# Unread products in TensorE's waits, and another end of the experts' stages

## The chip, the cores and the metric

One core of a Trainium2 chip runs the whole program. The metric is the device time of one execution in microseconds (us), the median of three runs.

## The reference, cut to what matters

Four residual blocks follow one another on 256 tokens of width 1024: two with a mixer and a convolutional feed-forward part, then two with an attention or retention mixer and a mixture of experts. All of it is in float32. Around the change this is computed:

```python
h = x
for layer in range(DEPTH):                              # even layer: delta rule + dilated attention
    mix = even_mixer(...) if layer % 2 == 0 else odd_mixer(...)
    h = layer_norm(DEEPNORM_ALPHA * h + mix, ...)
    ffn = conv_ffn(h, ...)
    h = layer_norm(DEEPNORM_ALPHA * h + ffn, ...)
...
# second block, twice: mixer, then experts; the experts' sum is weighted, gated, added to ALPHA * x,
# and normalised again
```

## The kernel before

The tokens stand in two halves of 128 partitions (h = 0, 1) and x in two column halves (c = 0, 1) of 512. Eight stages follow one another, numbered n = 0 to 7: mixers are even numbers, feed-forward parts are 1 and 3, experts are 5 and 7. Each stage begins by turning the normalised x by TensorE and ends with a norm on VectorE. In an experts' stage a routing part chooses the tokens, a gather product collects those of each pair of experts (q), gate, up and down products follow, and a scatter product adds the pair's result to four PSUM banks, one for each h and c, which stay open over all pairs. Weights are streamed into a ring of slots in a fixed order. After pair 8 a branch on a flag decides whether some further pairs are needed; in these runs it is not taken.

Of the kernel before, what the change touches and what calls it, by code (L numbers as in the profile page):

```python
# [10 lines left out]
ALU = mybir.AluOpType  # L11
ACT = mybir.ActivationFunctionType
X = mybir.AxisListType.X
ALPHA = 4 ** 0.25
# [208 lines left out]
def all_loads():  # L223

    out = [("we", 6), ("we", 7), ("we", 8), ("wev",), ("wev2",)] + [("we", j) for j in range(6)]
    out += [("ada", k // 6, k % 6) for k in range(12)] + [("woe", 0), ("woe", 1)]

    def ffn(l):
        return [("wu", l, j) for j in range(11)] + [("wd", l, j) for j in range(5)] + [("wdl", l)]

    out += ffn(0)
    ada = [("ada", 2 + k // 6, k % 6) for k in range(12)]
    out += [("wo", 0), ("wo", 1), ("wo", 2), ("wov", 0), ("wo", 3)] + ada[:2] + [("wov", 1)] + ada[2:]
    out += [("woo", 0), ("woo", 1)] + ffn(1)

    one, two = moe_loads(0, 0, 12), moe_loads(1, 0, 12)
    out += [("ws", j) for j in (0, 4, 1, 2, 5, 3)] + one[:3] + [("wso", 0), ("wso", 1)] + one[3:]
    out += [("wr", j) for j in range(6)] + [("wrv", 0), ("wrv", 1), ("wrv", 2), ("wrv", 3), ("wr", 6), ("wr", 7)]
    out += two[:2] + [("wro", j) for j in range(4)] + two[2:]
    return out  # L240
# [12 lines left out]

ELSEWHERE = {("wov", 1): 2, ("ada", 2, 2): 0}

# [114 lines left out]
def emit(nc, ctx, ins, out):  # L370
# [81 lines left out]

    ident = K("ident")
    x = xs[:, :].rearrange("p (t n) -> p t n", t=2)
    xT = xTs[:, :].rearrange("p (k n) -> p k n", k=8)
# [203 lines left out]
    def tensor():  # L659
        def bank(*key, ring=R8):  # L660
            ap, before = ps.take(key, ring)
            if before is not None:
                t.wait_ge(*ps.emptied(before))
            return ap

        mm = t.matmul

        def tr(o, i):
# [13 lines left out]

        def x_transposed(n):
            for h in range(2):
                turn_x(n, h)

        def xT_ready(n, h=1):
# [219 lines left out]

        def even():
            first_tiles(0, ("we", 6), "qb")
            t.wait_ge(*PAR)  # L910
# [365 lines left out]
        def moe(l):  # L1276
            n, m = 5 + 2 * l, M[l]
            x_transposed(n)
            o = pat["rw"][0]
# [13 lines left out]
            for h in range(2):  # L1293
                r = mm(b[:, 16 * h:16 * h + 16], m.hd[:, h * 128:h * 128 + 128], fold16, True, True)
            r.then_inc(s_pe, t.did("rt", n))
            gate_row(1 + 2 * l, m.gk, a)
            sl = m.qs[:, 0:32]
            t.wait_ge(*v("sl", n))
# [114 lines left out]

            def scatter(q):
                t.wait_ge(*v("y", n, q))
                t.wait_ge(*a("pt", n, q))
                for h in range(2):
                    for c in range(2):
                        if q == 0:
                            bank("acc", n, 2 * h + c, ring=(2 * h + c,))  # L1420
                        for s_, part in enumerate((m.yh, m.yl)):
                            r = mm(acc[2 * h + c], m.pt[q % 2][:, 128 * h:128 * h + 128], part[:, c * 512:c * 512 + 512],
                                   q == 0 and s_ == 0, q in (8, 11) and s_ == 1)
                    r.then_inc(s_pe, t.did("scat", n, q, h))

            def span(lo, hi):
                for q in range(lo, hi):
                    gate_up(q)
                    if q > lo:
                        scatter(q - 1)  # L1430
                    turn(q)
                    if q + 1 < hi:
                        if GROUP[q + 1][1] == 0:
                            gather(GROUP[q + 1][0])
                        way_back(q + 1)
                    down_q(q)

            first_gather()
            way_back(0)
            span(0, 9)  # L1440

            t.wait_ge(*v("eids", n, 6))
            flag = t.e.value_load(m.eids[0:1, 7:8], min_val=0, max_val=1)
            scatter(8)
            seen, had = dict(t.seen), t.n
            with t.e.If(flag > 0):
                gather(GROUP[9][0])
                way_back(9)
                span(9, 12)
                scatter(11)  # L1450
            with t.e.Else():
                t.e.wait_ge(s_pe, had)
                t.e.sem_inc(s_pe, t.n - had)
            t.seen = seen
            for i in range(4):
                t.note("dn", n, "half", i // 2, i % 2)
            t.note("pre", n)

        def ret():
            first_tiles(6, ("wr", 0), "pr", Q.xT)  # L1460
            for i in range(20):
# [53 lines left out]
    def vector():  # L1515
# [89 lines left out]

        def statistics(h, c):
            v.own()
            v.e.bn_stats(small[:, 560 + 12 * h + 6 * c:566 + 12 * h + 6 * c], x[:, h, c * 512:c * 512 + 512]).then_inc(s_dve, v.did())  # L1608

# [5 lines left out]

        def normal(n, h):
            v.wait_ge(*g("rstd", n, h))
            for c in range(2):
                xx = x[:, h, c * 512:c * 512 + 512]
                ts(xx, xx, small[:, 600 + 4 * h:601 + 4 * h], small[:, 603 + 4 * h:604 + 4 * h], ALU.subtract, ALU.mult) \  # L1620
                    .then_inc(s_dve, v.did("ln", n, h, c))
            v.note("ln", n, h)

        def norm(n, src, gated):

            v.note("pre", n)
            for h in range(2):
                for c in range(2):
                    v.wait_ge(*t("dn", n, "half", h, c))
                    if (n, h) != (5, 1):  # L1630
                        residual(n, src, gated, h, c)
                    statistics(h, c)
                variance(n, h)
                if (n, h) == (5, 0):

                    v.wait_ge(*t("dn", n, "half", 1, 1))
                    for c in range(2):
                        residual(n, src, gated, 1, c)
                normal(n, h)

        def last_norm(n, src):

            v.note("pre", n)
            v.wait_ge(*t("dn", n, "half", 1, 1))
            for c in range(2):
                residual(n, src, False, 0, c)
            for c in range(2):
                residual(n, src, False, 1, c)
            for c in range(2):
                statistics(0, c)  # L1650
            variance(n, 0)
            v.wait_ge(s_row, 256)
            gain, bias = lnp[:, 0:1024], lnp[:, 1024:2048]
            stt(x[:, 0, :], x[:, 0, :], small[:, 600:601], gain, ALU.subtract, ALU.mult).then_inc(s_dve, v.did())
            v.wait_ge(*g("rstd", n, 0))
# [3 lines left out]
            for c in range(2):  # L1659
                xx, cc = x[:, 1, c * 512:c * 512 + 512], slice(c * 512, c * 512 + 512)  # L1660
                stt(xx, xx, small[:, 604:605], gain[:, cc], ALU.add, ALU.mult).then_inc(s_dve, v.did())
                stt(xx, xx, small[:, 607:608], bias[:, cc], ALU.mult, ALU.add).then_inc(s_dve, v.did("out", 1 + c))
# [41 lines left out]
        def even():  # L1704
# [67 lines left out]
            for u, k in GDN:  # L1772
                if u is None:
                    if k == 0:
                        for i in range(4):
                            v.wait_ge(*a("gdDT", i))
# [361 lines left out]
        def moe(l):  # L2138
# [3 lines left out]
            for f, k in ((fold16, 4), (m.fold, 2)):  # L2142
                red(f, ident.rearrange("p (a j) -> p j a", a=k)[:, 0:f.shape[1], :], ALU.add).then_inc(s_dve, v.did("fold", n))
            x_transposed(n, cols)

# [108 lines left out]
            def span(lo, hi):  # L2254
                for j in range(lo, hi):
# [26 lines left out]
                    for c in range(2):  # L2282
# [3 lines left out]
                            .then_inc(s_dve, v.did("free", "y", n, j, c))  # L2286
                    v.note("y", n, j)
                    if j < 7:
# [18 lines left out]
            if l == 0:  # L2307
                norm(n, lambda i: psum[:, i, :], False)
            else:
                last_norm(n, lambda i: psum[:, i, :])  # L2310

# [122 lines left out]
    def scalar():  # L2434
# [567 lines left out]
        spare = kc[:, 1024:2048]  # L3002
        a.wait_ge(*v("sum", 7, 1))
        act(spare, x[:, 1, :], ACT.Copy, accum_out=small[:, 608:609]).then_inc(s_act, a.did())
        act(small[:, 604:605], small[:, 608:609], ACT.Copy, scale=-1.0 / 1024).then_inc(s_act, a.did("mean", 7))
        act(spare, x[:, 1, :], ACT.Square, bias=small[:, 604:605], accum_out=small[:, 609:610]).then_inc(s_act, a.did())
        act(small[:, 606:607], small[:, 609:610], ACT.Identity, scale=1.0 / 1024, bias=epsc[1e-5]).then_inc(s_act, a.did("var", 7))
# [12 lines left out]
    def gpsimd():  # L3020
# [102 lines left out]

        g.memset(ones[:, :], 1.0).then_inc(s_pool, g.did())
        g.memset(neg1[:, :], -1.0).then_inc(s_pool, g.did())
# [264 lines left out]
```

## Time and profile before

| what | value |
|---|---|
| median of three runs | 1854.35 us (1853.68 to 1856.28) |
| the profiled execution | 1848.91 us, span 1847.2 us |
| mean granted TensorE clock | 0.971 of full speed |
| PE busy | 1729.3 us (94%) |
| DVE busy | 962.7 us (52%) |
| ACT busy | 655.4 us (35%) |
| TensorE's wait for the normalised x, all stages | 19.9 us in 5 waits, longest 7.0 us |
| TensorE's wait for one load of the modulation weights | 2.7 us |
| both low parts of the last pair's result, on VectorE | 1.45 us |

PE is TensorE, DVE is VectorE, ACT is ScalarE, POOL is GpSimd. PEq is the sequencer of TensorE. The granted clock is a share of 2.4 GHz: 1.00 is 2.4 GHz and 0.50 is 1.2 GHz. A matmul's end is modelled, so a busy PE is not one at its peak. Shares of busy time are averages over stages with different limits.

### The profile page before, as it was taken

The numbers are of one execution on the slowest core, as the hardware profiler recorded it, in microseconds if no ns is written. First come the engines' busy times: TensorE is split into PE (matmuls) and PEld (weight loads), VectorE is DVE, ScalarE is ACT, GpSimd is POOL, SyncE is SP. The second block draws the span as 40 slices with busy tenths as digits, with TensorE's granted clock in tenths as the row PEclk, the third lists the DMA queues.
The fourth block names the chain that finished last, engine by engine and source line by source line (L and its number), as shares of the span: only waits on it lengthen the run. The fifth ranks groups of instructions, "written<-read, shape, count | busy, mean of one in ns | idle before, by whom it ended". The sixth has DMA issues, their size and how long they took to land. (4 is left out here: it accounts for less than half of the span.)

```text
span 1847.2 us, 25549 instructions
## 1 busy us (share of the span) xinstructions
PE 1729.3 (94%) x10304; PEld 1278.5 (69%) x10304; DVE 962.7 (52%) x1789; ACT 655.4 (35%) x1102; POOL 229.1 (12%) x217
## 2 busy tenths in 40 slices
PE   7999999999999989999999979999899999899986
PEld 7787876699887644999888754443499897544433
DVE  1185653688541554787456653232267767433323
ACT  1026223467530324666346431111144464311101
POOL 0000000164111130353003202000000200100000
PEclk9999999999999989999999989999989999899998
DMA  7422187446434485455334649999834555799994
GB/s 295 155 92 92 65 307 268 169 163 228 171 137 159 183 358 210 170 216 189 139 144 183 241 187 420 420 420 420 343 133 149 198 205 199 311 420 420 420 420 178
DMA packets 51851, 443.02 MB, mean 240 GB/s; under 512 B 5900, under 2 KB 6160, under 8 KB 9104
## 3 DMA queue, kind: packets, MB, share of 16 engines
q1 hardware_dynamic: 47664, 426.79, 59.1%
q0 software_dynamic: 2480, 8.92, 1.4%
q10 hardware_dynamic: 1584, 5.61, 0.8%
q8 instruction: 84, 1.38, 0.3%
q14 instruction: 39, 0.32, 0.0%
HBM read 440.25 MB, written 1.05 MB: 239 GB/s over the span
## 5 line engine op out<-in xcount | busy, mean ns | idle before, releaser
L82 PE MATMUL ps<-ringx,arena 128*64 128x512 f32 x1056 | 276.9, 594 | 11.2 <-DMA ringx<-in_mu 4.1
L88 ACT ACTIVATE arena<-ps 128x384 f32<-128x384 f32 (+5 forms) x233 | 101.6, 436 | 500.2 <-PE ps L82 305.7
L82 PE MATMUL ps<-xsplit_f,wsplit_f 128*128 128x256 f32 x2112 | 258.6, 286 | 4.1 <-ACT xsplit_f L88 4.1
L82 PEld LDWEIGHTS ps<-xsplit_f,wsplit_f 128*128 128x128 f32 x2112 | 258.2, 195 | 4.7 <-ACT xsplit_f L88 4.7
L82 PE MATMUL ps<-ring,arena 128*64 128x512 f32 (+1 forms) x704 | 228.4, 597 | 8.1 <-DMA ring<-in_mu 7.8
L91 DVE TENSOR_TENSOR wsplit_f<-ring,wsplit_f 128x1024 fp32r<-128x1024 f32 x132 | 180.6, 1372 | 70.3 <-ACT wsplit_f L88 70.3
L82 PEld LDWEIGHTS ps<-ringx,arena 128*64 128x64 f32 x1056 | 88.9, 137 | 174.6 <-issue 154.1
L82 PE MATMUL ps<-xTs,ring 128*128 128x256 f32 (+1 forms) x960 | 188.8, 356 | 5.7 <-DVE arena L91 3.8
L82 PEld LDWEIGHTS ps<-xTs,ring 128*128 128x128 f32 x960 | 163.4, 194 | 27.8 <-issue 5.8
L88 ACT ACTIVATE wsplit_f<-ring 128x1024 fp32r<-128x1024 f32 x132 | 138.2, 1051 | 57.8 <-PE ps L82 56.5
L91 DVE TENSOR_TENSOR ringlo<-ring,ringhi 128x1024 fp32r<-128x1024 f32 x88 | 120.4, 1384 | 59.0 <-ACT ringhi L88 58.7
L82 PEld LDWEIGHTS ps<-ring,arena 128*64 128x64 f32 (+1 forms) x704 | 79.8, 147 | 101.9 <-issue 86.1
L82 PE MATMUL ps<-arena 128*128 128x128 f32 (+5 forms) x1128 | 137.6, 298 | 4.2 <-DVE arena L91 1.8
L91 POOL TENSOR_TENSOR small<-small,half 128x1 f32<-128x1 f32 x16 | 8.9, 559 | 1047.0 <-DVE small L95 1046.5
L91 DVE TENSOR_TENSOR arena<-arena,ps 128x384 f32<-128x384 f32 (+2 forms) x74 | 42.9, 579 | 180.6 <-PE ps L82 166.2
L82 PEld LDWEIGHTS ps<-arena 128*128 128x128 f32 (+2 forms) x1128 | 124.1, 186 | 15.6 <-DVE arena L91 3.5
L99 DVE SCALAR_TENSOR_TENSOR arena<-ps,cp_sb,arena 128x255 f32<-128x255 f32 (+2 forms) x230 | 110.8, 482 | 44.7 <-ACT arena L88 33.3
L82 PE MATMUL ps<-wsplit_f,gsplit 128*128 128x512 f32 x528 | 120.1, 389 | 0.0
L82 PEld LDWEIGHTS ps<-wsplit_f,gsplit 128*128 128x128 f32 x528 | 99.0, 188 | 20.5
L88 ACT ACTIVATE ringhi<-ring 128x1024 fp32r<-128x1024 f32 x88 | 91.6, 1052 | 53.6 <-PE ps L82 44.9
L91 POOL TENSOR_TENSOR arena<-arena 128x256 f32<-128x256 f32 (+1 forms) x58 | 78.3, 1350 | 198.7 <-DVE arena L91 112.5
L82 PE MATMUL ps<-xth,ringhi 128*128 128x256 f32 x320 | 94.9, 296 | 1.9 <-DVE ringlo L91 1.4
(186 smaller groups left out, 2417.6 us busy)
## 6 DMA issues: line engine op xcount, KB each, us to landing
ring<-in_ada SPq DMA_DIRECT2D x24, 2048.0 KB, 8.3
ring<-in_wu SPq DMA_DIRECT2D x22, 2048.0 KB, 8.1
ringx<-in_mg SPq DMA_DIRECT2D x44, 1024.0 KB, 21.8
ringx<-in_mu SPq DMA_DIRECT2D x44, 1024.0 KB, 24.9
ringx<-in_md SPq DMA_DIRECT2D x44, 1024.0 KB, 26.1
ring<-in_md SPq DMA_DIRECT2D x24, 1024.0 KB, 25.6
ring<-in_mg SPq DMA_DIRECT2D x24, 1024.0 KB, 21.4
ring<-in_mu SPq DMA_DIRECT2D x24, 1024.0 KB, 24.1
```

Of the source, the lines that this page charges most:

```text
L82: return self.e.matmul(o, l, r, start=start, stop=stop, skip_group_check=True)
L88: return self.e.activation(o, i, f, **k)
L91: return self.e.tensor_tensor(o, a, b, op)
L99: return self.e.scalar_tensor_tensor(out=o, in0=a, scalar=s, in1=b, op0=op0, op1=op1)
```

## The change

1. `warm` issues TensorE products into the next PSUM bank, whose result nobody reads: at the program's beginning, between and after the transposes of a stage's x, in the experts' routing, ahead of the first gather, ahead of the last scatter and at the start of the retention stage.
2. The branch after pair 8 is taken ahead of pair 8's scatter, and both ways contain that scatter.
3. A scatter does the column half c = 0 for both token halves first, and waits for that column half alone. The last one signals each of the four banks by itself.
4. ALPHA x is added to the four banks by a TensorE product with ALPHA times the identity, during pairs 2 to 5. VectorE's additions at the end are gone; statistics, normalisation and ScalarE's sums of the last stage read PSUM.
5. Two orders change: one load of the weights moves behind a neighbour and two loads swap slots; and in the delta rule one loop of four runs 1, 2, 3, 0.

```diff
-    out += [("wo", 0), ("wo", 1), ("wo", 2), ("wov", 0), ("wo", 3)] + ada[:2] + [("wov", 1)] + ada[2:]
+    out += [("wo", 0), ("wo", 1), ("wo", 2), ("wov", 0), ("wo", 3)] + ada[:3] + [("wov", 1)] + ada[3:]
...
-ELSEWHERE = {("wov", 1): 2, ("ada", 2, 2): 0}
+ELSEWHERE = {("ada", 2, 2): 2, ("wov", 1): 0}
...
+    idle = kc[:, kat["rot"][0]:kat["rot"][0] + 256]
...
-            if before is not None:
+            if before is not None and before[0] != "warm":
                 t.wait_ge(*ps.emptied(before))
...
+        def warm(count, w=None, ring=R8):
+
+            b = bank("warm", t.n, ring=ring)
+            ps.turn[ring] -= 1
+            for _ in range(count):
+                if w is None:
+                    mm(b[:, 0:256], ident, idle, True, True)
+                else:
+                    mm(b[:, 0:128], w, w, True, True)
...
-        def x_transposed(n):
+        def x_transposed(n, between=(2, 2)):
             for h in range(2):
                 turn_x(n, h)
+                if between[h]:
+                    warm(between[h])
...
         def even():
+            t.wait_ge(*g("ones"))
+            warm(28, ones[:, :])
             first_tiles(0, ("we", 6), "qb")
...
-            x_transposed(n)
+            x_transposed(n, (6, 0))
...
             r.then_inc(s_pe, t.did("rt", n))
+            warm(3)
             gate_row(1 + 2 * l, m.gk, a)
+            warm(2, ring=(0, 1, 2, 3))
...
-            def scatter(q):
-                t.wait_ge(*v("y", n, q))
+            def scatter(q, end=False):
                 t.wait_ge(*a("pt", n, q))
-                for h in range(2):
-                    for c in range(2):
+                for c in range(2):
+                    t.wait_ge(*v("y", n, q, c))
+                    for h in range(2):
...
+                        if end:
+                            r.then_inc(s_pe, t.did("dn", n, "half", h, c))
+                    if not end:
+                        r.then_inc(s_pe, t.did("scat", n, q, c))
+
+            def residual(i):
+
+                t.wait_ge(*v("alpha"))
+                t.wait_ge(*g("gx", n))
+                mm(acc[i], K("exch"), x[:, i // 2, (i % 2) * 512:(i % 2) * 512 + 512], False, False)
...
+                    if 2 <= q < 6:
+                        residual(q - 2)
...
+            warm(3, ring=MOE_BANKS)
             first_gather()
             way_back(0)
             span(0, 9)
+            warm(2, ring=MOE_BANKS)
...
-            scatter(8)
             seen, had = dict(t.seen), t.n
             with t.e.If(flag > 0):
+                scatter(8)
                 gather(GROUP[9][0])
                 way_back(9)
                 span(9, 12)
-                scatter(11)
+                scatter(11, True)
             with t.e.Else():
+
                 t.e.wait_ge(s_pe, had)
-                t.e.sem_inc(s_pe, t.n - had)
+                t.e.sem_inc(s_pe, t.n - had - 4)
+                t.seen, t.n = dict(seen), t.n - 4
+                scatter(8, True)
...
         def ret():
+            warm(4, ring=MOE_BANKS)
...
+        def experts_norm(n):
+
+            v.note("pre", n)
+            for c in range(2):
+                v.wait_ge(*t("dn", n, "half", 0, c))
+                statistics(0, c, psum[:, c, :])
+            variance(n, 0)
+
+            v.wait_ge(*t("dn", n, "half", 1, 0))
+            statistics(1, 0, psum[:, 2, :])
+            normal(n, 0, psum)
+            v.wait_ge(*t("dn", n, "half", 1, 1))
+            statistics(1, 1, psum[:, 3, :])
+            variance(n, 1)
+            normal(n, 1, psum)
+
+        def last_norm(n):
+
+            v.note("pre", n)
             for c in range(2):
-                residual(n, src, False, 0, c)
-            for c in range(2):
-                residual(n, src, False, 1, c)
-            for c in range(2):
-                statistics(0, c)
+                v.wait_ge(*t("dn", n, "half", 0, c))
+                statistics(0, c, psum[:, c, :])
             variance(n, 0)
...
-                        for i in range(4):
+
+                        for i in (1, 2, 3, 0):
...
+            if l == 0:
+
+                ts(K("exch"), ident, ALPHA, None, ALU.mult).then_inc(s_dve, v.did("alpha"))
...
-        a.wait_ge(*v("sum", 7, 1))
-        act(spare, x[:, 1, :], ACT.Copy, accum_out=small[:, 608:609]).then_inc(s_act, a.did())
+        a.wait_ge(*t("dn", 7, "half", 1, 1))
+        last = psum[:, 2:4, :].rearrange("p a n -> p (a n)")
+        act(spare, last, ACT.Copy, accum_out=small[:, 608:609]).then_inc(s_act, a.did())
```

## Rows read from the trace of the kernel before

**Rows 1.** Timeline, last stage's end: start us, us, engine, line, what; idle before, releaser.
```profile
1831.59 0.63 PE L82 MATMUL ps<-ylo,way 128*128 128x512 f32 x1
...
1833.55 2.85 DVE L99 SCALAR_TENSOR_TENSOR xs<-xs,ps 128x512 f32<-128x512 f32 x4 [3.97 <-PEq L1453]
```

**Rows 2.** Timeline, end of the first experts' stage.
```profile
1336.16 0.69 DVE L99 SCALAR_TENSOR_TENSOR xs<-xs,ps 128x512 f32<-128x512 f32 x1 [4.53 <-PEq L1453]
...
1341.61 1.97 PE L85 MATMUL ps<-kc_sb,xs 128*128 128x128 f32 x8 [7.02 <-DVE xs L96]
```

**Rows 3.** Windows: feed-forward start, routing, experts' body; busy us, PEclk, DMA share, GB/s.
```profile
core 0: us, PE busy (x) PEld busy (x) DVE busy (x) ACT busy (x) POOL busy (x), PEclk, DMA share, GB/s
...
740.00:744.00 4.00, 2.54 (x11) 2.57 (x12) 2.34 (x7) 3.59 (x9) 0.00 (x0) 0.50 1.04 442
...
1584.00:1588.00 4.00, 2.50 (x13) 2.27 (x12) 2.69 (x15) 2.08 (x3) 0.00 (x0) 0.50 1.01 418
...
1616.00:1800.00 184.00, 176.03 (x864) 76.00 (x859) 58.83 (x189) 24.43 (x51) 4.57 (x4) 1.00 1.01 420
```

More of the change, by code:

```diff
@@ L1422, in scatter @@
                             r = mm(acc[2 * h + c], m.pt[q % 2][:, 128 * h:128 * h + 128], part[:, c * 512:c * 512 + 512],
-                                   q == 0 and s_ == 0, q in (8, 11) and s_ == 1)
-                    r.then_inc(s_pe, t.did("scat", n, q, h))
+                                   q == 0 and s_ == 0, end and s_ == 1)
+                        if end:
[6 more added lines that the diff above has]
+                mm(acc[i], K("exch"), x[:, i // 2, (i % 2) * 512:(i % 2) * 512 + 512], False, False)
             def span(lo, hi):
@@ L1449, in moe @@
                 span(9, 12)
-                scatter(11)
+                scatter(11, True)
             with t.e.Else():
                 t.e.wait_ge(s_pe, had)
-                t.e.sem_inc(s_pe, t.n - had)
+                t.e.sem_inc(s_pe, t.n - had - 4)
+                t.seen, t.n = dict(seen), t.n - 4
+                scatter(8, True)
             t.seen = seen
-            for i in range(4):
-                t.note("dn", n, "half", i // 2, i % 2)
             t.note("pre", n)
         def ret():
+            warm(4, ring=MOE_BANKS)
             first_tiles(6, ("wr", 0), "pr", Q.xT)
@@ L1604, in residual, with statistics @@
                 v.note("free", *key_of(n, 2 * h + c))
-        def statistics(h, c):
+        def statistics(h, c, src=None):
             v.own()
-            v.e.bn_stats(small[:, 560 + 12 * h + 6 * c:566 + 12 * h + 6 * c], x[:, h, c * 512:c * 512 + 512]).then_inc(s_dve, v.did())
+            v.e.bn_stats(small[:, 560 + 12 * h + 6 * c:566 + 12 * h + 6 * c], x[:, h, c * 512:c * 512 + 512] if src is None else src) \
+                .then_inc(s_dve, v.did())
         def variance(n, h):
@@ L1614, in variance, with normal @@
             ts(small[:, 602 + 4 * h:603 + 4 * h], mv[:, 1:2], 1e-5, None, ALU.add).then_inc(s_dve, v.did("var", n, h))
-        def normal(n, h):
+        def normal(n, h, sums=None):
             v.wait_ge(*g("rstd", n, h))
@@ L1619, in normal @@
                 xx = x[:, h, c * 512:c * 512 + 512]
-                ts(xx, xx, small[:, 600 + 4 * h:601 + 4 * h], small[:, 603 + 4 * h:604 + 4 * h], ALU.subtract, ALU.mult) \
+                ts(xx, xx if sums is None else sums[:, 2 * h + c, :], small[:, 600 + 4 * h:601 + 4 * h], small[:, 603 + 4 * h:604 + 4 * h], ALU.subtract, ALU.mult) \
                     .then_inc(s_dve, v.did("ln", n, h, c))
+                if sums is not None:
+                    v.note("free", *key_of(n, 2 * h + c))
             v.note("ln", n, h)
@@ L1629, in norm @@
                     v.wait_ge(*t("dn", n, "half", h, c))
-                    if (n, h) != (5, 1):
-                        residual(n, src, gated, h, c)
+                    residual(n, src, gated, h, c)
                     statistics(h, c)
                 variance(n, h)
-                if (n, h) == (5, 0):
-                    v.wait_ge(*t("dn", n, "half", 1, 1))
-                    for c in range(2):
-                        residual(n, src, gated, 1, c)
                 normal(n, h)
-        def last_norm(n, src):
+        def experts_norm(n):
             v.note("pre", n)
-            v.wait_ge(*t("dn", n, "half", 1, 1))
-            for c in range(2):
-                residual(n, src, False, 0, c)
-            for c in range(2):
-                residual(n, src, False, 1, c)
-            for c in range(2):
-                statistics(0, c)
+            for c in range(2):
[5 more added lines that the diff above has]
+            normal(n, 0, psum)
+            v.wait_ge(*t("dn", n, "half", 1, 1))
+            statistics(1, 1, psum[:, 3, :])
[3 more added lines that the diff above has]
+            v.note("pre", n)
+            for c in range(2):
+                v.wait_ge(*t("dn", n, "half", 0, c))
+                statistics(0, c, psum[:, c, :])
             variance(n, 0)
@@ L1653, in last_norm @@
             gain, bias = lnp[:, 0:1024], lnp[:, 1024:2048]
-            stt(x[:, 0, :], x[:, 0, :], small[:, 600:601], gain, ALU.subtract, ALU.mult).then_inc(s_dve, v.did())
+            stt(x[:, 0, :], psum[:, 0:2, :].rearrange("p a n -> p (a n)"), small[:, 600:601], gain, ALU.subtract, ALU.mult).then_inc(s_dve, v.did())
             v.wait_ge(*g("rstd", n, 0))
@@ L1660, in last_norm @@
                 xx, cc = x[:, 1, c * 512:c * 512 + 512], slice(c * 512, c * 512 + 512)
-                stt(xx, xx, small[:, 604:605], gain[:, cc], ALU.add, ALU.mult).then_inc(s_dve, v.did())
+                v.wait_ge(*t("dn", n, "half", 1, c))
+                stt(xx, psum[:, 2 + c, :], small[:, 604:605], gain[:, cc], ALU.add, ALU.mult).then_inc(s_dve, v.did())
                 stt(xx, xx, small[:, 607:608], bias[:, cc], ALU.mult, ALU.add).then_inc(s_dve, v.did("out", 1 + c))
@@ L1774, in even @@
                     if k == 0:
-                        for i in range(4):
+                        for i in (1, 2, 3, 0):
                             v.wait_ge(*a("gdDT", i))
@@ L2286, in span @@
                             .then_inc(s_dve, v.did("free", "y", n, j, c))
-                    v.note("y", n, j)
+                        v.note("y", n, j, c)
                     if j < 7:
@@ L2307, in moe @@
             if l == 0:
-                norm(n, lambda i: psum[:, i, :], False)
+                experts_norm(n)
             else:
-                last_norm(n, lambda i: psum[:, i, :])
+                last_norm(n)
         def ret():
@@ L3002, in scalar @@
         spare = kc[:, 1024:2048]
-        a.wait_ge(*v("sum", 7, 1))
-        act(spare, x[:, 1, :], ACT.Copy, accum_out=small[:, 608:609]).then_inc(s_act, a.did())
+        a.wait_ge(*t("dn", 7, "half", 1, 1))
+        last = psum[:, 2:4, :].rearrange("p a n -> p (a n)")
+        act(spare, last, ACT.Copy, accum_out=small[:, 608:609]).then_inc(s_act, a.did())
         act(small[:, 604:605], small[:, 608:609], ACT.Copy, scale=-1.0 / 1024).then_inc(s_act, a.did("mean", 7))
-        act(spare, x[:, 1, :], ACT.Square, bias=small[:, 604:605], accum_out=small[:, 609:610]).then_inc(s_act, a.did())
+        act(spare, last, ACT.Square, bias=small[:, 604:605], accum_out=small[:, 609:610]).then_inc(s_act, a.did())
         act(small[:, 606:607], small[:, 609:610], ACT.Identity, scale=1.0 / 1024, bias=epsc[1e-5]).then_inc(s_act, a.did("var", 7))
@@ L3122, in plain @@
             norm(n)
-        g.memset(ones[:, :], 1.0).then_inc(s_pool, g.did())
+        g.memset(ones[:, :], 1.0).then_inc(s_pool, g.did("ones"))
         g.memset(neg1[:, :], -1.0).then_inc(s_pool, g.did())
```

## Prediction

> Two things bound the kernel where the change acts. In the body of the experts' stages the weights do: the DMA engines are full at 420 GB/s [rows 3], so products added there (ALPHA x on TensorE) should be free, and time gained there is worth nothing. At the stages' ends and beginnings a chain through TensorE, VectorE and GpSimd decides, and there a microsecond is a microsecond.
>
> Last stage's end: the last scatter product ends at 1832.22 us, and VectorE starts at 1833.55, released by TensorE's sequencer, which had the branch to take; then come 2.85 us of additions of ALPHA x [rows 1]. Both leave the path: 1.3 + 2.85 us. Statistics read PSUM while the other half is still scattered, about 1 us, and the scatter starts up to 0.7 us earlier, half of the 1.45 us for both low parts. Sum: 5.5 us.
>
> First experts' stage: the same gap stands ahead of 1336.16, and TensorE idles 7.02 us before the transposes at 1341.61 [rows 2]. Without branch, additions and the early addition for the other half I expect some 2.5 us of idling: 4.5 us, and 0.7 from the scatter.
>
> Clock: the feed-forward stage's beginning and the experts' routing run at 0.50 of the clock, which is 1.2 GHz, after such idling [rows 3]. If the unread products hold 2.4 GHz, half of TensorE's busy time there comes back: the 2.54 of 4 us and 2.50 of 4 us in the two rows give 1.2 us each; over two feed-forward starts, two routings and the retention stage's start I put 7 us, discounted to 5.5. They stand in waits, so most cost nothing. The two changes of order: 1.5 us, from single waits.
>
> Sum: 5.5 + 5.2 + 5.5 + 1.5 = 17.7 us, so 1836.5 us, range 1827 to 1845.
>
> The strongest way to the other side: the unread products outlast their waits and delay each stage's first real products while the jump ahead of the scatter exposes its fetch, eating the gains and adding 5 us, 1859 us. Chances: faster 0.93, same 0.04, slower 0.03.

## The result

The changed kernel took 1825.02 us (median of four runs, 1817.71 to 1827.46) beside 1854.01 us for the kernel before: a ratio of 0.9847, 95% interval 0.9821 to 0.9873. That is 29.0 us less, where 17.7 us was forecast, and 2 us below the range. Measured once more, in a later series, the ratio was 0.9865 (0.9843 to 0.9886), 1826.98 beside 1851.67 us. Executions of one kernel differ by several us here (before: 1844.33 to 1856.76 in one series of 15), and the two profiles are at opposite ends of their kernels: before's execution took 1848.91 us, after's 1827.46. So the two spans differ by only 21.5 us, and what the parts are worth is taken from the timed runs.

The page of the kernel after: its span, TensorE's busy time, and the clock in 40 slices.

```profile
span 1825.7 us, 25869 instructions
...
PE 1750.6 (96%) x10464; PEld 1292.0 (71%) x10464; DVE 959.6 (53%) x1782; ACT 655.1 (36%) x1102; POOL 229.9 (13%) x217
...
PEclk9899999999999899999999999999999999999999
```

TensorE is busier (1750.6 against 1729.3 us) in a shorter span, since the unread products and the products of ALPHA x count as busy. The mean granted clock rose from 0.971 to 0.987.

The timeline of the kernel after, end of the last stage; this answers [rows 1].

```profile
1811.61 1.13 PE L82 MATMUL ps<-kc_sb 128*128 128x256 f32 x4
...
1813.13 0.50 PE L82 MATMUL ps<-yhi,way 128*128 128x512 f32 x1 [0.39 <-DVE ylo L91]
...
1814.50 1.50 DVE L1640 BATCH_NORM_STATS2 small<-ps 128x6 f32<-128x512 f32 x2 [0.66 <-DVEq L2351]
1814.62 0.40 PE L82 MATMUL ps<-yhi,way 128*128 128x512 f32 x1
1814.86 0.40 PE L82 MATMUL ps<-ylo,way 128*128 128x512 f32 x1
```

The first row is the unread products in the wait for the last pair's result. Statistics start at 1814.50 on PSUM while the last scatter products still run; before, VectorE started 1.33 us behind the last one, and the statistics came behind 2.85 us of additions. From the last product's end to the end of the span it was 15.0 us before (1847.2 - 1832.22) and is 10.4 us now (1825.7 - 1815.26).

The timeline of the kernel after, end of the first experts' stage; this answers [rows 2].

```profile
1324.06 0.47 PE L82 MATMUL ps<-yhi,way 128*128 128x512 f32 x1 [2.31 <-PEq L1484]
...
1325.77 0.39 PE L82 MATMUL ps<-ylo,way 128*128 128x512 f32 x1
1326.00 1.89 PE L82 MATMUL ps<-kc_sb 128*128 128x256 f32 x8
...
1328.57 0.66 PE L85 MATMUL ps<-kc_sb,xs 128*128 128x128 f32 x4 [0.69 <-DVE xs L96]
...
1331.26 1.66 DVE L96 TENSOR_SCALAR xs<-ps,small 128x512 f32<-128x512 f32 x2 [0.66 <-POOL small L91]
...
1333.28 7.22 PE L82 MATMUL ps<-arena,ring 128*128 128x128 f32 x48 [3.20 <-ACT arena L88]
```

From the last scatter product's end (1326.16) to the first transpose (1328.57) it is 2.4 us, where TensorE had idled 7.02; unread products (1326.00) fill most of it. But the first row shows that the jump (the branch taken ahead of the scatter) is not free here: TensorE waits 2.31 us for its own sequencer ahead of the scatter. And the last row shows a wait that has grown: TensorE idles 3.20 us ahead of the retention stage's first products, where it had been 1.26 us. The row of before:

```profile
1344.84 5.39 PE L82 MATMUL ps<-arena,ring 128*128 128x128 f32 x25 [1.26 <-ACT arena L88]
```

The profile puts the wait down to ScalarE. But in the kernel's order of banks three of the four banks that these products fill are banks of the scatter's sums, and the kernel gives those free only behind VectorE's normalisation, which now reads them (the row at 1331.26, last end 1332.91). In all four profiles with the new end the products start 0.36 us after that normalisation. No run gave them other banks, so this cause is read from code and traces and not tested by a run of its own.

Windows of the kernel after that answer [rows 3]: feed-forward start, routing, experts' body (columns: window, length, busy us of each engine with counts, granted clock, DMA share, GB/s).

```profile
core 0: us, PE busy (x) PEld busy (x) DVE busy (x) ACT busy (x) POOL busy (x), PEclk, DMA share, GB/s
734.00:738.00 4.00, 2.67 (x14) 1.76 (x13) 2.08 (x6) 3.63 (x8) 0.00 (x0) 1.00 1.01 430
1571.00:1575.00 4.00, 3.51 (x23) 3.01 (x24) 3.38 (x18) 1.49 (x2) 0.00 (x0) 1.00 1.02 424
1602.00:1786.00 184.00, 179.00 (x878) 78.60 (x875) 58.83 (x189) 24.84 (x51) 2.98 (x3) 1.00 1.01 420
```

Both beginnings now run at 2.4 GHz. The body is as it was, 420 GB/s. Matched product by product with the trace of before, the changed kernel is 15.65 us ahead at the first products of this body (1600 us of before) and 15.74 us ahead near its end (1800 us): the ALPHA x products there cost nothing.

### The profile page after: what moved, and what is told of

Same layout as the page of the kernel before. It is cut to its first block and busy times, and to the rows that moved or that the text cites. A ratio compares the mean times of both kernels' runs of the same rounds, so it can differ in the third digit from the quotient of the medians.

```text
span 1825.7 us, 25869 instructions
## 1 busy us (share of the span) xinstructions
PE 1750.6 (96%) x10464; PEld 1292.0 (71%) x10464; DVE 959.6 (53%) x1782; ACT 655.1 (36%) x1102; POOL 229.9 (13%) x217
## 5 line engine op out<-in xcount | busy, mean ns | idle before, releaser
L82 PEld LDWEIGHTS ps<-xsplit_f,wsplit_f 128*128 128x128 f32 x2112 | 254.1, 192 | 6.6 <-ACT xsplit_f L88 4.2
```

What stands on the lines that cost most here:

```text
L82: return self.e.matmul(o, l, r, start=start, stop=stop, skip_group_check=True)
```

## The experiments

Each part was put into the kernel before alone, and one kernel is the changed one without its unread products. Savings in us are (1 - ratio) times the median of the kernel before measured beside it (1851.16 us for the first four, 1851.67 for the last two).

**The delta rule's loop alone.**

```diff
-                        for i in range(4):
+                        for i in (1, 2, 3, 0):
```

> The kernel before, with one change: the delta rule's loop of four on VectorE runs 1, 2, 3, 0. Theory A (the order was sized far too small): in the trace of before VectorE sits 5.57 us in front of unit 0's operand and TensorE idles 3.84 us behind it and then works at 0.50 of the clock; the loop alone should give 5 to 6 us, so about 0.3% less than before. Theory B (the order is worth under 1 us and the unread products make up the difference): within 1.5 us of before.

Measured: 1844.68 us, ratio 0.9967 (0.9954 to 0.9979): 6.1 us saved. The timeline of the kernel before at this loop:

```profile
184.66 2.32 DVE L91 TENSOR_TENSOR arena<-arena,ps 128x384 f32<-128x384 f32 x4 [5.57 <-ACT arena L88]
...
185.86 5.39 PE L82 MATMUL ps<-xTs,ring 128*128 128x256 f32 x16 [3.84 <-DVE arena L91]
```

The same place with the loop's order changed alone:

```profile
178.42 7.07 PE L82 MATMUL ps<-xTs,ring 128*128 128x256 f32 x32
...
179.22 0.55 DVE L91 TENSOR_TENSOR arena<-arena,ps 128x384 f32<-128x384 f32 x1
...
180.92 0.55 DVE L91 TENSOR_TENSOR arena<-arena,ps 128x384 f32<-128x384 f32 x1 [1.15 <-ACT arena L88]
...
182.80 0.55 DVE L91 TENSOR_TENSOR arena<-arena,ps 128x384 f32<-128x384 f32 x1 [1.33 <-ACT arena L88]
...
184.68 0.55 DVE L91 TENSOR_TENSOR arena<-arena,ps 128x384 f32<-128x384 f32 x1 [1.33 <-ACT arena L88]
```

Before, all four of VectorE's products stood behind the operand that ScalarE makes last; the banks they empty came free late, and TensorE idled 3.84 us. The 16 products behind that gap took 5.39 us, where 32 take 7.07 without a gap, so 16 take some 3.6 us: 1.8 us went to the clock. 3.84 + 1.8 = 5.6 us, near the 6.1 measured; the 48 products behind them begin at 191.09 us before and at 185.33 us here, 5.8 us earlier, from equal starts (178.40 and 178.42). Theory A holds, B falls.

**The new end of the experts' stages alone.** Edit: items 2 to 4 of the change, and no other.

> The kernel before with the new end of the experts' stages alone (branch ahead of the scatter, column halves, ALPHA x on TensorE), no unread products and the old orders. Theory A: what the prediction gave these terms, 5.5 + 5.2 us, holds: about 10.7 us less than before, 0.58%; the two traces show 4.7 and 6.1 us. Theory B says the same. Only if the end is worth 16 us or more does it explain the miss.

Measured: 1841.81 us, ratio 0.9944 (0.9927 to 0.9961): 10.4 us saved (7.2 to 13.5), against 10.7 forecast. So the end does not explain what was missing. Its timeline at the first experts' stage, without unread products:

```profile
1335.01 0.47 PE L82 MATMUL ps<-yhi,way 128*128 128x512 f32 x1 [3.50 <-PEq L1476]
...
1340.24 1.97 PE L85 MATMUL ps<-kc_sb,xs 128*128 128x128 f32 x8 [2.02 <-DVE xs L96]
1344.95 1.41 PE L82 MATMUL ps<-arena,ring 128*128 128x128 f32 x5 [2.74 <-ACT arena L88]
```

The jump costs TensorE 3.50 us ahead of the scatter, and the idling before the transposes is 2.02 us instead of 7.02. But the next stage's first products then wait 2.74 us instead of 1.26. From VectorE's start on the low parts of the last pair's result (1330.18 us before, 1332.23 us here) to these products (1344.84 and 1344.95 us) it takes 12.72 us instead of 14.66: of the gain 1.9 us are left, where 5.2 were forecast for this stage. In the last stage it takes 13.33 us instead of 19.07 from the same point (1827.47 and 1828.13 us) to the end of the span, 5.7 us less, where 5.5 were forecast. So the pair of traces shows 7.7 us, near the lower end of what the runs allow.

**The unread products alone.** Edit: item 1 of the change, and no other.

> The kernel before with the unread products alone, at all their places. Theory A: 1.7 us at the beginning, 2.5 and 3 us in the two routings and about 1 us in the feed-forward starts and the retention start, as the two traces show: 7 to 9 us less than before. Theory B: they also keep the clock up inside the stages and give 13 us or more.

Measured: 1845.18 us, ratio 0.9973 (0.9957 to 0.9989): 5.0 us saved, against 5.5 forecast; theory B's 13 us falls, and A's 7 to 9 lies at the interval's upper end (8.0). Windows of this kernel, routing of the last stage and start of the retention stage:

```profile
1580.00:1584.00 4.00, 3.28 (x20) 2.41 (x18) 3.18 (x17) 1.92 (x3) 0.00 (x0) 1.00 1.01 416
1334.00:1350.00 16.00, 12.27 (x60) 10.86 (x59) 9.47 (x18) 4.92 (x10) 1.10 (x2) 0.57 0.23 75
```

They hold 2.4 GHz in the routing, but with the old end the retention start still falls to 0.57. Matched product by product with the trace of before, this kernel gains 1.3 us at the program's beginning, 0.6 and 0.1 us at the two feed-forward starts, 2.0 and 3.4 us in the two routings, and loses 0.4 us at the retention start; it also loses 1.5 us between 620 and 700 us, where its clock fell (0.62 from 626 to 634 us, 1.00 before).

**The changed kernel without the unread products.** Edit: every call of `warm` is dropped.

> The changed kernel without any unread product; the end and both orders stay. Theory A: 10.7 + 5.5 us and whatever the order of the loads gives, so 16 to 18 us less than before, about 0.9%. Theory B: 11 to 13 us less, with the rest of the measured difference missing.

Measured: 1832.73 us, ratio 0.9900 (0.9882 to 0.9918): 18.5 us saved. That is theory A's size. The loop and the end alone make 16.5 of it, so the order of the loads was left as a candidate: in this kernel's timeline TensorE met no wait for modulation weights until 665.39 us, while with the new end alone it waited 2.81 and 2.34 us for them.

**The order of the loads alone.**

```diff
-    ... + ada[:2] + [("wov", 1)] + ada[2:]
+    ... + ada[:3] + [("wov", 1)] + ada[3:]
...
-ELSEWHERE = {("wov", 1): 2, ("ada", 2, 2): 0}
+ELSEWHERE = {("ada", 2, 2): 2, ("wov", 1): 0}
```

> The kernel before with one change: the third load of the second modulation weights goes ahead of the value load, and the two swap slots. The parts measured alone so far give 6.1 (loop), 10.4 (end) and 5.0 us (unread products), 21.5 us; the whole gave more. Theory C (the order of the loads holds most of the rest): in the trace with the new end alone TensorE waits 2.81 and 2.34 us for modulation weights around 660 us and works at the lower clock after it, and with both orders changed the first two of these waits are gone: 4 to 6 us less than before, 0.2 to 0.3%. Theory D (the order is worth no more than the single wait of 2.7 us in the trace of before, about 1 us as predicted; the rest is that the unread products and the new end help one another): 0 to 1.5 us less.

Measured: 1845.20 us, ratio 0.9966 (0.9954 to 0.9978): 6.3 us saved. Theory C holds, D falls. The timeline of the kernel before, SyncE's issues (in_ada: modulation weights, in_wov: the value load) and TensorE's products with them:

```profile
587.67 14.06 SPq L114 DMA_DIRECT2D ring<-in_ada  x2
607.80 0.33 SPq L114 DMA_DIRECT2D ring<-in_wov  x1
617.60 69.74 SPq L114 DMA_DIRECT2D ring<-in_ada  x10
```
```profile
650.27 1.92 PE L82 MATMUL ps<-ring,gate 128*32 128x512 f32 x16
...
657.79 3.64 PE L82 MATMUL ps<-ring,gate 128*32 128x512 f32 x16 [2.66 <-DMA ring<-in_ada]
...
664.65 3.13 PE L82 MATMUL ps<-ring,gate 128*32 128x512 f32 x16
```

The same with the order of the loads changed alone:

```profile
589.35 20.45 SPq L114 DMA_DIRECT2D ring<-in_ada  x3
619.28 0.33 SPq L114 DMA_DIRECT2D ring<-in_wov  x1
```
```profile
655.69 1.92 PE L82 MATMUL ps<-ring,gate 128*32 128x512 f32 x16
...
660.48 1.92 PE L82 MATMUL ps<-ring,gate 128*32 128x512 f32 x16
...
664.09 1.92 PE L82 MATMUL ps<-ring,gate 128*32 128x512 f32 x16
...
674.35 2.41 PE L82 MATMUL ps<-ring,gate 128*32 128x512 f32 x16 [1.84 <-DMA ring<-in_ada]
```

Before, the wait of 2.66 us also slowed the groups of 16 products behind it from 1.92 to 3.64 and 3.13 us, another 2.9 us. With the third modulation load issued ahead of the value load that wait and the slow groups are gone, and one of 1.84 us stands later. In this pair of traces the same product begins 2.09 us later ahead of the stretch (103.41 and 105.50) and 1.98 us earlier behind it (1027.64 and 1025.67): 4.1 us within it, less than the 6.3 of the timed runs. The trace of the new order has a loss ahead of these loads, at 0.64 of the clock from 629 to 637 us (1.00 before); the kernel with the new end alone, which has the old order, lost time there too. Behind that loss, from 632.61 to 680.84 us of before (637.94 and 679.24 here), the new order gains 6.9 us.

**The changed kernel again.** No edit.

> The changed kernel once more, unaltered, beside the order of the loads alone. Theory C: the four parts add up, so 25 to 28 us less than before, 1.35 to 1.5%. Theory D: the same total, but without a share for the loads, so more than 25 us less while the loads alone give under 1.5. If it comes out at 22 us or below, the first measurement stood high and nothing is missing beyond the loop.

Measured: 1826.98 us, ratio 0.9865 (0.9843 to 0.9886): 25.0 us saved. The four parts alone make 6.1 + 10.4 + 5.0 + 6.3 = 27.8 us, between this 25.0 and the 28.4 that the first ratio gives. So the four parts add up within what the runs resolve. Three of them add up less well: loop, end and loads make 22.8 us alone, while the kernel without unread products, which has all three, saved 18.5 (15.2 to 21.8). The sum of the three is itself uncertain by some 4.5 us, so the runs do not settle whether these parts overlap. Whether the unread products bring more beside the other parts than alone stays open: 25.0 - 18.5 = 6.5 us, against 5.0, with intervals wider than the difference.

## Why the prediction missed

The direction was right. Two small changes of order were sized at an eighth of what they measured alone, and two of the larger terms came near for partly other reasons than the forecast gave.

- **Main cause: the two orders, forecast at 1.5 us, save 12.4 us when each is measured alone.** With the delta rule's loop alone in the new order the kernel took 1844.68 us, a ratio of 0.9967 (6.1 us); with the order of the loads alone changed it took 1845.20 us, 0.9966 (6.3 us). The step that failed is "the two changes of order: 1.5 us, from single waits". In the trace of before the loop's wait is 3.84 us of TensorE's time at 185.86 us, released by VectorE's product with an operand that ScalarE finishes last, and the 16 products behind it take 5.39 instead of about 3.6 us. The load's wait is 2.66 us, and the groups of products behind it take 3.64 and 3.13 instead of 1.92 us. Both waits stood in the list of TensorE's waits (one of 3.8 us for VectorE's `arena`, one of 2.7 us for `ring<-in_ada`); neither was priced in full, and the half clock behind them was not counted. Setting the measured 12.4 us in place of 1.5 turns the forecast 17.7 us into 28.6; 29.0 and, the second time, 25.0 were measured. On top of the new stage end the orders may be worth less: the kernel with everything but the unread products saved 18.5 us and the one with the new end alone 10.4, which leaves 8.1 for them, with some 3 us of doubt on each number. That too is more than five times the forecast.
- **The end of the experts' stages, 5.5 us for the last and 5.2 us for the first: near in sum, but the second term missed.** With the new end alone the kernel took 1841.81 us, ratio 0.9944, 10.4 us less (7.2 to 13.5). The last stage came as forecast: VectorE no longer waits for the branch and makes no additions of ALPHA x, and from its start on the last pair's result to the end of the span 5.7 us are gone. (The forecast's own terms, 1.3, 2.85, 1 and 0.7 us, add up to 5.9 and not to 5.5.) In the first experts' stage TensorE's idling ahead of the transposes did shrink, from 7.02 to 2.02 us. Two things took most of that back. The branch did not just leave the path: the jump holds TensorE for 3.50 us ahead of the scatter with the new end alone, and for 2.31 us in the changed kernel; in the last stage the wait there is 0.39 us, for the result. And the forecast put at nothing that PSUM banks which VectorE normalises from come free later than banks it only adds from: three of them are the first that the next stage needs, and TensorE idles 2.74 us ahead of that stage's first products instead of 1.26. That it waits for the banks is read from the code and from the products' start, 0.36 us behind the normalisation in all four profiles with the new end; no run gave them other banks. They come 12.72 us instead of 14.66 us after VectorE's start on the last pair's result, 1.9 us less where 5.2 were forecast. So the traces show 7.7 us for both stages, and that 10.4 was measured so near to 10.7 is partly luck. With 1.9 in place of 5.2, besides 12.4 in place of 1.5, the forecast would be 25.3 us. The Trainium skill, "Runtime: NRT & Kernel Launch", section "Instruction fetch mechanics", states that a taken branch whose target lies outside the fetched pages stalls for a fetch; the wait of 2.31 us on TensorE's sequencer agrees with that, though no run here separates the fetch from the rest of the jump.
- **The unread products, 5.5 us: right in size, partly for another reason.** With them alone added the kernel took 1845.18 us, a ratio of 0.9973, 5.0 us less (2.0 to 8.0). Routing and feed-forward start went from 0.50 to 1.00 of the clock as forecast, but what that brought was not the same 1.2 us everywhere: in the traces the two routings gain 2.0 and 3.4 us and the two feed-forward starts 0.6 and 0.1. The retention stage's start gains nothing; in the changed kernel too the clock is 0.50 there from 1334 to 1336 us, behind the 3.20 us in which TensorE idles ahead of that stage's first products. Not in the forecast was the program's beginning, 1.3 us: before, the first eight transposes took 1.97 us and the 48 products behind them 6.79 us; with products running during the load of x they take 1.09 and 5.60 us. The Trainium skill, "TensorE: Matmul & The Clock Gate", section "What's actually happening", says that the throttled state is the default and activity releases it; these durations agree.
- **The other side, products that outlast their waits and an exposed jump: did not happen in sum.** The jump was exposed in one stage, and the unread products cost 0.4 us at one start, but each of the two parts made the kernel faster.

## What to carry to other kernels

A wait of TensorE can cost its own length and then the products behind it at half clock, as both waits did here: read the durations of the next products beside the wait, and price both. Check that loops and load queues follow the order in which their operands are made and used; two small changes of order, measured alone, gave as much here as two rewritten stage ends (12.4 and 10.4 us). Before a bank is kept longer, look up who fills it next. Work for the end of a stage can move into a stretch where the DMA engines are full, and here it was free there.

## What the hardware showed that was not expected

The clock can fall in one execution and not in another, with the same instructions. Up to 560 us the kernel before and the one with the loads' order alone are the same program; the window from 84 to 92 us of before, then of the other:

```profile
84.00:92.00 8.00, 7.64 (x45) 6.78 (x46) 5.66 (x15) 1.20 (x5) 0.00 (x0) 1.00 0.14 60
```
```profile
84.00:92.00 8.00, 8.00 (x28) 6.61 (x29) 6.01 (x14) 1.13 (x4) 0.00 (x0) 0.50 0.02 9
```

TensorE does not idle in the second window and still runs at 1.2 GHz, 28 products instead of 45. Just before it, both kernels run 32 products of only 12 columns (3.64 us). The spell costs some 3 us: the same product begins 0.08 us later at 85.68 us of before and 3.11 us later at 88.90 us. What decides on it stays open. All four profiles with the new order of loads have this spell and the four with the old order do not, though nothing differs between the two kernels up to there; another spell, around 630 us, is in five of the eight profiles, with either order. Such spells explain in part why runs of one kernel differ by several us: in the series of 15 the mean granted clock was 0.975 in the fastest run and 0.969 in the slowest.

At the very beginning the records of the clock say 1.00 while the durations say otherwise: the first eight transposes of before took 1.97 us and the next eight, at 19.31 us, 1.04 us. The durations were taken as the measure. Normalising 512 columns from PSUM took VectorE 0.81 us where the same from SBUF took 0.55 us; here it was still cheaper than the additions that it replaced.
